# Recurrence projection weights by output channel, more low halves on GpSimd, two tiles normalised in halves

## What was changed

The recurrence projection's weights are cut by output channel: job c holds all 8 inner steps of channel group c. GpSimd writes the low halves of jobs 0, 2 and 3, where it wrote that of job 3 alone. The first two tiles are normalised in two column halves, the left by ScalarE and the right by VectorE, where ScalarE took the first tile and VectorE the second. The transfer of the fourth x tile goes ahead of job 3. The orders on ScalarE, VectorE and GpSimd around the first unit change with it.

```diff
--- before.py
+++ after.py
@@ -82,7 +82,7 @@
 HID = 4
 KEEP = 4
 
-POOL_JOBS = {3, JOB_V[1], JOB_V[3], JOB_OUT + 5, JOB_OUT + 7}
+POOL_JOBS = {0, 2, 3, JOB_V[1], JOB_V[3], JOB_OUT + 5, JOB_OUT + 7}
 
 
 GROUPS = []
@@ -208,8 +208,8 @@
 
     hT_hi = m.at(R_HT, "hT_hi", [KD, 896], F32R)
     hT_lo = m.at(R_HT + KD * 896 * 4, "hT_lo", [KD, 896], F32R)
-    wxl_hi = m.at(R_WXL, "wxl_hi", [KD, DA], F32R)
-    wxl_lo = m.at(R_WXL + 16384, "wxl_lo", [KD, DA], F32R)
+    wxl_hi = m.at(R_WXL, "wxl_hi", [NA, KD, P], F32R)
+    wxl_lo = m.at(R_WXL + 16384, "wxl_lo", [NA, KD, P], F32R)
     decay = m.at(R_LRU, "decay", [NA, 512])
     inflow = m.at(R_LRU + 8192, "inflow", [NA, 512])
     state = m.at(R_LRU + 16384, "state", [NA, 512])
@@ -324,7 +324,7 @@
 
         flat3 = lambda a: a.rearrange("p k n -> p (k n)")
         if j < JOB_GATES:
-            return flat3(wxl_hi[:, 2 * j:2 * j + 2, :]), flat3(wxl_lo[:, 2 * j:2 * j + 2, :])
+            return flat3(wxl_hi[:, j, :, :]), flat3(wxl_lo[:, j, :, :])
         if j == JOB_GATES:
             return (gw_hi[:, :, :, :].rearrange("p t g n -> p (t g n)"),
                     gw_lo[:, :, :, :].rearrange("p t g n -> p (t g n)"))
@@ -345,10 +345,10 @@
         "out_stored"))
     x_in, raw_in = sem("x_in", 8), sem("raw_in", RAW_SLOTS)
     w_hi_done, w_lo_dve, w_lo_pool = map(sem, ("w_hi_done", "w_lo_dve", "w_lo_pool"))
-    (var_ready, rstd_ready, z_coef, z_ready, z1_ready, turned, h_hi_done, h_part_done, h_lo_done, h_plain_done, b0_split, xl_done, xl_in, xl_ready,
+    (var_ready, rstd_ready, z_coef, z_ready, z_low_ready, turned, h_hi_done, h_part_done, h_lo_done, h_plain_done, b0_split, xl_done, xl_in, xl_ready,
      conv_done, xc_hi_done, xc_lo_done, gates_done, gate_act_done, gate_in, recur_ready, root_done, u_done,
      scan_done) = map(sem, (
-        "var_ready", "rstd_ready", "z_coef", "z_ready", "z1_ready", "turned", "h_hi_done", "h_part_done", "h_lo_done",
+        "var_ready", "rstd_ready", "z_coef", "z_ready", "z_low_ready", "turned", "h_hi_done", "h_part_done", "h_lo_done",
         "h_plain_done", "b0_split", "xl_done", "xl_in", "xl_ready", "conv_done", "xc_hi_done", "xc_lo_done", "gates_done",
         "gate_act_done", "gate_in", "recur_ready", "root_done", "u_done", "scan_done"))
     (pool_const, soft_act, rates_ready, proj_done, proj_hi, proj_lo, mask_done, q_halo_done, res_row, carried, y_lru_done,
@@ -436,10 +436,9 @@
 
     def wait_norm(eng, n):
 
-        if n == 1:
-            eng.wait_ge(z1_ready, 1)
-        else:
-            eng.wait_ge(z_ready, n if n else 1)
+        eng.wait_ge(z_ready, n + 1)
+        if n < N0:
+            eng.wait_ge(z_low_ready, n + 1)
 
     def norm_tiles(s):
 
@@ -506,9 +505,9 @@
             load_job(1)
             load_x(TILE_OF_BLOCK[1][0])
             load_job(2)
+            load_x(TILE_OF_BLOCK[1][1])
             load_job(3)
-            for t in TILE_OF_BLOCK[1][1:]:
-                load_x(t)
+            load_x(TILE_OF_BLOCK[1][2])
             load_job(4)
             for t in TILE_OF_BLOCK[2][:2]:
                 load_x(t)
@@ -640,19 +639,20 @@
             for n in range(N0):
                 norm_of(n)
             done_norm = N0 + len(TILE_OF_BLOCK[1])
-            for j in sorted(POOL_JOBS)[:1]:
-                weights_lo(j)
+            weights_lo(0)
             norm_of(N0)
-            for k in range(KD):
-                h_low(0, k)
-            for n in range(N0 + 1, done_norm):
-                norm_of(n)
+            weights_lo(2)
+            norm_of(N0 + 1)
             for s in range(UNITS):
                 for b, k in turn_blocks(s):
                     h_low(b, k)
                 xl_head(s)
+                if s == 0:
+                    weights_lo(3)
                 if s < 2:
                     xc_low(s)
+                if s == 0:
+                    norm_of(N0 + 2)
                 for _ in norm_tiles(s):
                     norm_of(done_norm)
                     done_norm += 1
@@ -854,7 +854,7 @@
 
                 t = NORM_ORDER[n]
                 r, i = rows(t), n % 3
-                a = z_slot(t)[0:r, :]
+                a = z_slot(t)[0:r, 0:D // 2 if n < N0 else D]
                 act.wait_ge(z_coef, n + 1)
                 nc.scalar.activation(a, a, ACT.Identity, scale=rstd[0:r, i, :], bias=z_shift[0:r, i, :]
                                      ).then_inc(z_ready, 1)
@@ -867,14 +867,15 @@
             nc.scalar.activation(soft[:, 1, :], soft[:, 0, :], ACT.Exp, scale=-1.0).then_inc(soft_act, 1)
             normalise(0)
             weights_hi(0)
+            normalise(1)
             for k in range(KD):
                 h_high(0, k)
-                if k % 2 and k < KD - 1:
-                    weights_hi((k + 1) // 2)
+                if k == 5:
+                    weights_hi(1)
             done_norm = N0 + len(TILE_OF_BLOCK[1])
             normalise(N0)
-            weights_hi(JOB_GATES)
             act.wait_ge(rates_ready, 1)
+            weights_hi(2)
             for s in range(UNITS):
                 for b, k in turn_blocks(s):
                     h_high(b, k)
@@ -896,8 +897,10 @@
                 if s == 0 or s >= NA:
                     xl_evacuate(s)
                 if s == 0:
-                    for n in range(N0 + 1, done_norm):
-                        normalise(n)
+                    weights_hi(3)
+                    normalise(N0 + 1)
+                    weights_hi(JOB_GATES)
+                    normalise(N0 + 2)
                 if s >= 5 and (s - 5) % NA == 0:
                     root((s - 5) // NA)
                 if s in FRONT_JOBS:
@@ -1060,7 +1063,7 @@
                 slot = x_slot(t)
                 times = sum(x_slot(i) == slot for i in range(t + 1))
                 dve.wait_ge(x_in[slot], 16 * times)
-                if n >= 3 and n != 4:
+                if n >= 3:
                     wait_norm(dve, n - 3)
                 mean_and_var(z_slot(t)[0:rows(t), :], rows(t), n % 3, var_ready)
 
@@ -1186,22 +1189,22 @@
                 stats_of(n)
             for d in (9, 7):
                 chain(v.scalar_tensor_tensor(rate[:, 0, :], rate[:, 0, :], 1.0 / d, soft[:, 3, :], ALU.add, ALU.mult))
-            z1 = z_slot(NORM_ORDER[1])
-            dve.wait_ge(z_coef, 2)
-            v.tensor_scalar(z1, z1, rstd[:, 1, :], z_shift[:, 1, :], ALU.mult, ALU.add).then_inc(z1_ready, 1)
+            for n in range(N0):
+                low = z_slot(NORM_ORDER[n])[:, D // 2:D]
+                dve.wait_ge(z_coef, n + 1)
+                v.tensor_scalar(low, low, rstd[:, n, :], z_shift[:, n, :], ALU.mult, ALU.add
+                                ).then_inc(z_low_ready, 1)
             done_norm = N0 + len(TILE_OF_BLOCK[1])
-            for j in range(4):
-                if j not in POOL_JOBS:
-                    weights_lo(j)
-                h_partial(0, 2 * j)
-                h_partial(0, 2 * j + 1)
-                if j == 1:
-                    stats_of(N0)
-            for n in range(N0 + 1, done_norm):
-                stats_of(n)
+            for k in range(KD):
+                h_partial(0, k)
+                if k == 5:
+                    weights_lo(1)
+            stats_of(N0)
             rates()
+            stats_of(N0 + 1)
+            convolve(0)
             weights_lo(JOB_GATES)
-            convolve(0)
+            stats_of(N0 + 2)
             for s in range(UNITS):
                 for b, k in turn_blocks(s):
                     h_partial(b, k)
@@ -1470,11 +1473,10 @@
                 for k in range(KD):
                     if c == 0:
                         wait_h_low(pe, b, k)
-                    if s == 0 and k % 2 == 0:
-                        wait_low(pe, JOB_XL + k // 2)
-                    last = three_passes(nc.tensor, bank(2 + s % 2)[:, 0:n], wxl_hi[:, k, bass.ts(c, P)],
-                                        wxl_lo[:, k, bass.ts(c, P)], hT_hi[:, k, at],
-                                        hT_lo[:, k, at], k == 0, k == KD - 1)
+                    if b == 0 and k == 0:
+                        wait_low(pe, JOB_XL + c)
+                    last = three_passes(nc.tensor, bank(2 + s % 2)[:, 0:n], wxl_hi[:, c, k, :], wxl_lo[:, c, k, :],
+                                        hT_hi[:, k, at], hT_lo[:, k, at], k == 0, k == KD - 1)
                 last.then_inc(xl_done, 1)
 
             def gates(s):
@@ -1492,8 +1494,11 @@
                 last.then_inc(gates_done, 1)
 
             for n, t in enumerate(TILE_OF_BLOCK[0]):
-                wait_norm(pe, n)
                 for k in range(6):
+                    if k == 0:
+                        pe.wait_ge(z_ready, n + 1)
+                    if k == KD // 2:
+                        pe.wait_ge(z_low_ready, n + 1)
                     last = nc.tensor.transpose(turn_bank(k)[:, bass.ts(n, P)], z_slot(t)[:, bass.ts(k, P)],
                                                ident[:, :])
                     if n == N0 - 1:
@@ -1727,7 +1732,7 @@
```

(2 more changed lines are left out.)

## The program it belongs to

```python
h = layer_norm(x, ln_in_g, ln_in_b)
z = h @ w_in + b_in                      # 1024 x 2560, columns q, k, v, xl, gl
q, k, v, xl, gl = jnp.split(z, ...)      # 512 columns each
y_attn = chunk_band_attention(q, k, v, rel_table)
xl = causal_dwconv(xl, lconv_w, lconv_b) # 4 taps
y_lru = rg_lru(xl, w_a, b_a, w_x, b_x, lam) * jax.nn.gelu(gl)
h = layer_norm(ALPHA * h + concat(y_attn, y_lru) @ w_out + b_out, ln1_g, ln1_b)
u = causal_dwconv(h @ w_up + b_up, fconv_w, fconv_b)
val, gate = jnp.split(u, 2)
h = layer_norm(ALPHA * h + (gelu(gate) * val) @ w_down + b_down, ln2_g, ln2_b)
```

## Baseline

| what | value |
|---|---|
| time, median of 3 runs | 574.28 us (573.56 to 574.93) |
| profiled execution, span of its slowest core (core 5) | 574.3 us |
| spans of all cores | 569.1 to 574.3 us |
| TensorE busy | 524.3 us (91%) |
| VectorE busy | 425.2 us (74%) |
| ScalarE busy | 319.3 us (56%) |
| GpSimd busy | 203.1 us (35%) |
| TensorE busy from 24 to 32 us, from 32 to 40, from 40 to 48 | 5.81, 6.53, 4.83 of 8.00 us |
| TensorE busy from 56 to 72 us | 16.00 of 16.00 us |
| TensorE busy from 90 to 130 us, from 130 to 170 | 37.55, 35.42 of 40.00 us |

### Its profile

One profiled execution on the slowest core, in us unless ns is written; L12 is line 12 of the kernel. 1 busy time (PEld: TensorE's weight loads), 2 busy tenths in 40 slices (PEclk: granted clock), 3 DMA queues, 4 the chain that ended last, 5 costly groups with the idle time before them and its releaser, 6 DMA issues.

```text
span 574.3 us, 8636 instructions; the slowest of 8 cores (569.1 to 574.3 us)
## 1 busy us (share of the span) xinstructions
PE 524.3 (91%) x3183; PEld 475.2 (83%) x3183; DVE 425.2 (74%) x688; ACT 319.3 (56%) x494; POOL 203.1 (35%) x315
## 2 busy tenths in 40 slices
PE   2677999897999999999899899799999999999994
PEld 1676987796888899888899888599999999999993
DVE  5887999988584878811577635669889888887866
ACT  3678989995585477211566630065565556445520
POOL 1432657667361602520464310103321232232212
PEclk9788999998999999999899989979999999999998
DMA  7823090000005145040031081165665655655401
GB/s 218 258 81 112 3 291 0 1 2 1 1 1 139 74 148 172 11 147 8 2 105 42 4 261 67 57 210 176 193 216 190 211 180 184 188 187 177 156 1 73
DMA packets 18656, 65.30 MB, mean 114 GB/s; under 512 B 2211, under 2 KB 2739, under 8 KB 18614
## 3 DMA queue, kind: packets, MB, share of 16 engines
q1 hardware_dynamic: 18614, 64.75, 35.2%
HBM read 63.69 MB, written 1.05 MB: 113 GB/s over the span
## 4 chain that ended last, share of the span: by engine, by line
PE 68%; DVE 11%; ACT 7%; issue 5%; POOL 4%; DMA 3%; DVEq 0%; SPq 0%; POOLq 0%; ACTq 0%
PE pair L195 19%; PE pair L196 19%; PE pair L197 19%; PE pair L1638 5%; PE pair L1581 2%; DMA raw<-in_weights 2%; POOL state L636 2%; DVE pair L1087 1%; PE pair L1591 1%; POOL xc_lo L627 1%; DMA z<-in_x 1%; ACT z L859 1%; ACT hT_hi L802 1%; DVE wo_lo L1036 1%; ACT pair L823 1%
## 5 line engine op out<-in xcount | busy, mean ns | idle before, releaser
L195 PE MATMUL pair<-h1T_hi,ffn_hi 128*128 128x258 f32 x352 | 100.7, 286 | 0.5 <-DVE h1T_lo L1344 0.5
L196 PE MATMUL pair<-h1T_lo,ffn_hi 128*128 128x258 f32 x352 | 100.3, 285 | 0.0
L197 PE MATMUL pair<-h1T_hi,ffn_lo 128*128 128x258 f32 x352 | 100.2, 285 | 0.0
L793 ACT ACTIVATE ffn_hi<-raw 128x1024 fp32r<-128x1024 f32 x66 | 69.7, 1059 | 48.0 <-PE pair L197 32.0
L766 POOL TENSOR_SCALAR up<-up,cols 128x2 f32<-128x2 f32 x44 | 47.4, 1078 | 136.1 <-ACT up L1007 136.0
L1036 DVE TENSOR_TENSOR ffn_lo<-raw,ffn_hi 128x1024 fp32r<-128x1024 f32 x66 | 80.4, 1221 | 12.6 <-ACT ffn_hi L793 12.5
L195 PEld LDWEIGHTS pair<-h1T_hi,ffn_hi 128*128 128x128 f32 x352 | 67.4, 191 | 1.4 <-DVE h1T_lo L1344 0.6
L196 PEld LDWEIGHTS pair<-h1T_lo,ffn_hi 128*128 128x128 f32 x352 | 67.6, 192 | 0.8
L197 PEld LDWEIGHTS pair<-h1T_hi,ffn_lo 128*128 128x128 f32 x352 | 67.3, 191 | 0.0
L195 PE MATMUL pair<-hT_hi,wxl_hi 128*128 128x384 f32 (+2 forms) x160 | 58.2, 364 | 6.9 <-DVE hT_lo L1073 3.1
L196 PE MATMUL pair<-hT_lo,wxl_hi 128*128 128x384 f32 (+2 forms) x160 | 57.4, 359 | 0.0
(11 more groups left out here) (222 smaller groups left out, 1360.4 us busy)
## 6 DMA issues: line engine op xcount, KB each, us to landing
raw<-in_weights SPq DMA_DIRECT2D x95, 512.0 KB, 4.2
z<-in_x SPq DMA_DIRECT2D x16, 512.0 KB, 7.9
gain<-in_ln_g SPq DMA_DIRECT2D x2, 512.0 KB, 6.0
shift<-in_ln_b SPq DMA_DIRECT2D x2, 512.0 KB, 6.6
gain<-in_ln_in_g SPq DMA_DIRECT2D x1, 512.0 KB, 10.8
shift<-in_ln_in_b SPq DMA_DIRECT2D x1, 512.0 KB, 11.7
b_out<-in_b_out SPq DMA_DIRECT2D x1, 512.0 KB, 4.8
near_a<-in_near SPq DMA_DIRECT2D x1, 512.0 KB, 5.5
```

The lines of the kernel that those rows point to most:

```text
L195: pe.matmul(out, w_hi, x_hi, start=start, stop=False)
L196: pe.matmul(out, w_hi, x_lo, start=False, stop=False)
L197: return pe.matmul(out, w_lo, x_hi, start=False, stop=stop)
L793: nc.scalar.activation(hi, raw[:, j % RAW_SLOTS, :], ACT.Copy, scale=weight_scale(j)).then_inc(w_hi_done, 1)
```

## Measured

Change in run time: +0.22%.

| | before | changed |
|---|---|---|
| time, median of 20 runs each | 575.76 us | 576.91 us |
| time, undisturbed runs alone | 575.47 us (17 runs) | 576.87 us (19 runs) |
| ratio to before | | 1.0022, 95% interval 1.0013 to 1.0031 |
| profiled execution, time and span of its slowest core | 574.3 us span (core 5) | 576.34 us, 574.6 us span (core 4) |
| TensorE, VectorE, ScalarE, GpSimd busy | 524.3, 425.2, 319.3, 203.1 us | 520.7, 424.0, 318.8, 205.6 us |

The account below looks back on a forecast made before the run. The prediction took a chain through ScalarE, GpSimd and VectorE to bound the recurrence projection more than weights. Transposes start 2.0 us later, of which 1.7 reach the end: 576.0 us, range 572.4 to 578.0.

Parts of the forecast that it names:

- its last term: From the transposes of block 1 to the end: 1.7 of the 2.0 us by which they start later reach the end.
- The first product would end near 19 us: Recurrence projection on TensorE: with weights by output channel it needs one job instead of four, ending near 19 us, not 24.3.
- The first convolution would start near 28.5 us: VectorE, first unit: it waits for GpSimd's head copy, behind job 2's low half (2.37 us) and a norm (1.2).
- the gain of 0.9 us: First convolution on VectorE: a start near 28.5 us, where before it began at 29.42.
- The second convolution would start near 37.5 us: VectorE: gates' low half (1.2 us) and four statistics tiles (1.44 each) instead of three move it to 37.5 from 35.97.
- The first rounding of the next block: ScalarE, block 1: with the fifth tile's normalisation (1.3 us) behind the first convolution, it slides by about 2.5 us.
- The transposes would start near 40.5: TensorE, waiting on VectorE's low half: they start near 40.5 us instead of 38.50.
- The rival that the prediction named: Head copy on GpSimd 2 to 3 us sooner, second convolution ahead of 35.97, 572.8 us; faster was given 0.29.

## Looking back

### Why the prediction was right about the direction and the path, and mis-sized its last term

The prediction was 576.0 us, slower, in a range of 572.4 to 578.0; the median is 576.91 us against 575.76 before, a ratio of 1.0022 (1.0013 to 1.0031). It had given slower a chance of 0.46 and a time within 0.2% one of 0.25, and 0.22% lies at the border of the two. Its 1.7 us were added to 574.28 us, the median of three runs, which the twenty runs put at 575.76; the shift of 1.7 us is to be compared with a measured 0.22%, about 1.3 us.

**The main cause.** The new order puts VectorE's low half of the gates' weights (1.21 us) and one more tile of statistics (1.4 us) behind the first convolution of the recurrence, while VectorE stands idle for 4.98 us ahead of it. That order alone, put into the kernel before, made it slower by 0.53% (1.0035 to 1.0070), 2.2 us on the typical core (the median over the runs of the middle of the eight spans). The second part is GpSimd's low half of job 2: 2.34 us right ahead of the small copy that the first convolution waits for. Giving it back to VectorE in the changed kernel took 1.65 us off the typical core. With the job given back and the fifth tile's statistics, norm and normalisation moved ahead again, the typical core fell from 574.15 us to 570.8, that of before to about half a microsecond, though the gates' low half was still behind the first convolution, and the cut by output channel, job 0 on GpSimd, the halves and the new transfers were still in. The fifth tile ahead was worth 1.7 us there, from 572.5 to 570.8, and the gates' half, left behind, cost nothing that shows; it was not moved by itself. The cut alone left the typical core at 570.7 us; the halves, the transfers and job 0 on GpSimd were not tried by themselves.

**Step by step.**
- The first product would end near 19 us instead of 24.3. It ended at 19.5 on the profiled core. It buys nothing, since TensorE then waits 7.32 us for the bank that the first convolution frees.
- The first convolution would start near 28.5 us, behind job 2's low half and a norm on GpSimd. It started at 28.12. But the gain of 0.9 us over 29.42 was one against a late core: core 5, on which the sum stood, was 1.5 us behind the middle of its chip there. Over the eight cores the first convolution ends at 29.4 us before and 29.5 after, no gain.
- The second convolution would start near 37.5 us: 37.84. The sum named the gates' low half and a fourth tile of statistics, which from its own 28.5 give 37.7, not 37.5. It missed 0.64 us: the cast behind the first convolution took 0.93 us instead of 0.29, while GpSimd's low half of job 3 ran. The Trainium skill, page "SBUF — State Buffer", section "SBUF: two separate sides", says that GpSimd and such VectorE instructions as run in a mode of two ports, or read two inputs from the SBUF, hold one pair of ports in turn, each for a whole instruction. The trace agrees: GpSimd's subtraction ran from 28.09 to 30.46 us and the cast ended at 30.61.
- The first rounding of the next block would slide by 2.5 us: 36.74 to 39.29, 2.55. The transposes would start near 40.5: 40.65.
- "1.7 of these 2.0 us reach the end" is the term that was mis-sized. On the typical core the shift did not shrink but grew: 3.2 us at the second convolution, 3.8 at the fifth, 3.3 at the end. (The last figure is over all runs; in the two profiled executions the middle spans are 3.7 us apart.) A part of the growth is ScalarE's: with the fifth tile's normalisation behind the first convolution, its first rounding of the next block ends only when VectorE is done with the second convolution and its cast, VectorE's low half waits for it (0.18 us on the profiled core), and the transposes start 1.28 us behind that convolution's end instead of 1.00; with the order alone they do so too (1.28), and with the fifth tile ahead again they do not (1.00). The slow clock of the fourth product looks like a second part on the profiled cores (0.65 us a step instead of 0.36), but the kernel before had the slow clock there too on six of its eight cores (middle time 4.4 us, and 4.6 in the changed kernel), and keeping TensorE busy won back no more than 0.4 us on the typical core.
- And of those 3.3 us the measured time, which is the slowest core's, shows about 1.3. The kernel before has a tail that the changed one has not. A mean clock of 0.968 or less stood in 29 of 200 core spans before (their middle span 574.1 us), in 12 of 152 in a second set of its runs, and in 1 of 152 after. With eight cores to draw from, such a core was the slowest in 16 of the 25 runs before. Without such cores the slowest would have had 571.8 us before (median over the runs) and 575.1 after, which is the 3.3 us again. The two errors, too little on each core and no thought of the tail, worked against each other, and that they nearly cancelled is luck.
- The rival that the prediction named, the head copy 2 to 3 us sooner than summed and then 572.8 us, was in effect tried: with job 2's low half on VectorE the first convolution ended 2.1 us sooner, and the kernel was still no faster than the one before (575.16 us, ratio 0.9992 to 1.0021), because VectorE's work behind the convolution stayed and the second convolution ended 1.7 us later than before.

The stretch of low clock behind that tail can be seen in the kernel before as busy time by stretch (TensorE, its weight loads, VectorE, ScalarE, GpSimd, then the granted clock, DMA share and GB/s), in the attention. First core 5, then core 6:

```profile
274.00:290.00 16.00, 13.38 (x85) 12.35 (x85) 9.00 (x18) 8.05 (x17) 8.50 (x15) 0.89 0.09 32
322.00:338.00 16.00, 14.21 (x76) 12.77 (x75) 6.51 (x9) 7.53 (x12) 5.80 (x5) 0.79 0.47 152
```

```profile
274.00:290.00 16.00, 12.86 (x94) 11.70 (x93) 10.86 (x20) 9.33 (x19) 9.35 (x18) 1.00 0.10 34
322.00:338.00 16.00, 14.63 (x86) 12.64 (x85) 5.57 (x7) 7.41 (x10) 5.21 (x5) 1.00 0.64 176
```

Core 5 has 0.89 and 0.79 of the full clock where core 6 has all of it. From the first scores to the first product behind the attention it took 61.5 us, six of the other seven cores 58.5 or 58.6, and core 4 59.2. The stretch goes with the layout of the weights. The kernels without the cut by output channel had a mean clock of 0.968 or less in 41 of 352 core spans (before) and 9 of 40 (the new order alone), and the six kernels with it in 5 of 520. With nothing changed but the cut, it was 2 of 80 beside 29 of 200, which fits the 0.18% that this kernel gained while its typical core did not move. How a change in the first 30 us keeps the clock up 250 us later stays open.

### What to carry to other kernels

Before work is moved, ask what each in-order engine will owe between the two events that are linked: here VectorE's work of 2.6 us slid from ahead of a wait, where it was nearly free, to behind it, where the second convolution waited for it. A slow engine's long instruction should not stand ahead of its short one that others wait for. When the time is that of the slowest of eight cores, look at the list of spans first and reckon with the middle core and with the tail apart: 3.3 us on the middle core stood behind 1.3 us in the time. A sum that starts from the slowest core's trace takes over that core's bad luck.

### What was new about the hardware

- Some instructions of VectorE and GpSimd hold each other up to their end. A cast of 128 x 256 on VectorE took 0.29 us alone and 0.93, 1.69 and 1.72 us when it met a subtraction of 128 x 1024 on GpSimd, and ended about 0.15 us after it each time; a GpSimd coefficient of 128 x 1 took 0.26 us alone and 1.15 beside VectorE's subtraction, and its copy of 128 x 3 went from 0.19 to 0.99 us. The convolution's taps, 0.5 us each with one operand in PSUM, were not held up. A low half that is moved to the "free" engine at a bad moment slows the other.
- The same subtraction of 128 x 1024 takes GpSimd 2.37 us and VectorE 1.22, 1.94 times as long. The Trainium skill, page "GPSIMD Engine Reference", section "Elementwise — side-by-side cycle accounting", has 1.96 for an addition of twice that length; the trace agrees.
- A dip in the granted clock on a single core of eight (to a mean of 0.89 and 0.79 over two stretches of 16 us) costs that core about 3 us, and it took more than 2 us out of the 3.3 us between the two kernels. A change of the weights' layout alone took such spans from 29 of 200 to 2 of 80.
